# Fetching the chosen token rows by an indexed transfer, and loading part of the last expert's weights ahead

### What does this kernel compute?

```python
def expert_choice_ffn(xn, w_router, w_gate, w_up, w_down):
    B, S, D = xn.shape                      # 1, 512, 1024
    cap = EC_CAPACITY * S // N_EXPERTS      # 64
    aff = jax.nn.softmax((xn @ w_router).astype(jnp.float32), axis=-1)
    g, idx = lax.top_k(aff.swapaxes(1, 2), cap)
    bidx = jnp.arange(B)[:, None, None]
    xs = xn[bidx, idx]
    hid = jax.nn.silu(jnp.einsum('becd,edf->becf', xs, w_gate)) * jnp.einsum('becd,edf->becf', xs, w_up)
    y = jnp.einsum('becf,efd->becd', hid, w_down) * g[..., None].astype(xn.dtype)
    return jnp.zeros_like(xn).at[bidx, idx].add(y)
```

### What was edited?

In the second block's expert stages `xn` is first stored to the DRAM tensor `rows_x` (2 MB). For each pair, four small matmuls of `sel` with the token numbers give a list of 128 tokens; VectorE subtracts one, GpSimd starts an indirect DMA that brings the 128 rows of 4 KB into `xg2`, and TensorE transposes them by 8 transposes into the same banks as before. As `xn` is then no longer read, its area, the area of `xT` and a third one take three halves of the last expert's weights (both halves of gate and the first of up). They are loaded during the routing, after the router's product, after the store of the rows, and after the places are known; slots 0 to 2 are not loaded for the last expert, and the next layer's first loads into them are issued one expert earlier. Further, some semaphores of the first block's small loads are merged, so that their waits cover more loads (not shown), and the tables of places and shares in the second block have new areas. The core of the diff:

```diff
+        kept = [split(c, k=K // 2) for c in (x_sb[:, :], area(0, SLOT_COLS), area(10752, SLOT_COLS))]
+        xg2 = area(9216, 1024)
+        rank2, share2 = area(10240, NE2 * T), area(10240 + NE2 * T, NE2 * T)
+        of_token2 = area(10240 + 2 * NE2 * T, 1).bitcast(I32)
         vals = area(10240, NE1 * T * 4)
         y_rows = split(area(0, 2 * T * D), t=T)
         place = area(10752, 128)
-        gate = area(10880, 128)
...
+        rows2_in = sig("rows2_in", 16 * T)
+        kept_in = [sig(f"kept_in{i}", 16) for i in range(3)]
+        list2_mm, listed2, gathered2, turned2 = (sig(n) for n in ("list2_mm", "listed2", "gathered2", "turned2"))
...
-        PER_SLOT2 = 1 + NE2
+        PER_SLOT2 = [NE2 if s < 3 else 1 + NE2 for s in range(RING)]
...
-                with sp.Fori(1, NE2) as e:
+                sp.wait_ge(lgT2_mm.sem, lgT2_mm.at(1, l))
+                sp.dma_start(kept[0], w_gate2[:, l * NE2 + (NE2 - 1), 0]).then_inc(kept_in[0].sem, 16)
+                sp.wait_ge(rows2_in.sem, rows2_in.at(16 * T, l))
+                sp.dma_start(kept[1], w_gate2[:, l * NE2 + (NE2 - 1), 1]).then_inc(kept_in[1].sem, 16)
+                sp.wait_ge(places2.sem, places2.at(1, l))
+                sp.dma_start(kept[2], w_up2[:, l * NE2 + (NE2 - 1), 0]).then_inc(kept_in[2].sem, 16)
+                with sp.Fori(1, NE2 - 1) as e:
                     for s, (w, part) in enumerate(EXPERT):
                         released(s, l * NE2 + e)
                         load_rows(s, w, l * NE2 + e, part)
+                for s, (w, part) in enumerate(EXPERT):
+                    if s >= 3:
+                        released(s, l * NE2 + (NE2 - 1))
+                        load_rows(s, w, l * NE2 + (NE2 - 1), part)
...
-                    released(s, (l + 1) * NE2)
+                    released(s, l * NE2 + (NE2 - (s < 3)))
...
+                for t in range(T):
+                    pool.wait_ge(fnm["x"].sem, fnm["x"].at(t + 1, l))
+                    pool.nop(nofuse=True)
+                    pool.dma_start(rows_x[t * P:(t + 1) * P, :], xn[:, t, :]).then_inc(rows2_in.sem, 16)
+                pool.wait_ge(rows2_in.sem, rows2_in.at(16 * T, l))
+                pool.nop(nofuse=True)
+
+                def gather2(it):
+
+                    pool.wait_ge(listed2.sem, it + 1)
+                    pool.nop(nofuse=True)
+                    pool.indirect_dma_start(xg2, None, rows_x, bass.IndirectOffsetOnAxis(of_token2, 0),
+                                            bounds_check=S - 1, oob_is_err=False).then_inc(gathered2.sem, 16)
+
+                gather2(l * (NE2 // 2))
+                with pool.Fori(1, NE2 // 2) as pair:
+                    gather2(l * (NE2 // 2) + pair)
...
-            def gather(X, it, part=None):
-
-                pe.wait_ge(X["sel"].sem, X["sel"].at(it + 1))
-                for c in range(K) if part is None else range(4 * part, 4 * part + 4):
-                    mm = product(bank[c // 4][:, c % 4 * P:c % 4 * P + P],
-                                 [(xn[:, t, c * P:(c + 1) * P], sel[:, t, :]) for t in range(T)])
-                if part != 0:
-                    mm.then_inc(X["gath"].sem, 1)
+            def list_rows2(it):
+
+                pe.wait_ge(ex2["sel"].sem, it + 1)
+                product(bank[0][:, 0:1], [(sel[:, t, :], token[:, t:t + 1]) for t in range(T)])\
+                    .then_inc(list2_mm.sem, 1)
+
+            def turn_rows2(it, half):
+
+                if half == 0:
+                    pe.wait_ge(gathered2.sem, (it + 1) * 16)
+                for c in range(4):
+                    k = 4 * half + c
+                    mm = pe.transpose(bank[half][:, c * P:(c + 1) * P], xg2[:, k * P:(k + 1) * P], ident)
+                mm.then_inc(turned2.sem, 1)
...
-                            pe.wait_ge(landed2[s], (l * PER_SLOT2 + pair * 2 + (j + 2)) * 16)
+                            pe.wait_ge(landed2[s], (l * PER_SLOT2[s] + pair * 2 + (j + 2)) * 16)
 
                         for which in range(2):
                             if which and not j and not first:
                                 pe.wait_ge(X["selgT_ok"].sem, X["selgT_ok"].at(it))
+                            if which and not j and not last:
+                                list_rows2(it + 1)
                             for part in range(2):
-                                landed(2 * which + part)
+                                own = last and j and 2 * which + part < len(kept)
+                                if own:
+                                    pe.wait_ge(kept_in[2 * which + part].sem, kept_in[2 * which + part].at(16, l))
+                                    pe.nop(nofuse=True)
+                                else:
+                                    landed(2 * which + part)
                                 wide(bank[2 + which], part, [xs[:, k, C * j:C * j + C] for k in range(K)],
-                                     2 * which).then_inc(X["gu"].sem, 1)
+                                     kept[2 * which + part] if own else krows[2 * which + part]).then_inc(X["gu"].sem, 1)
                         if not j and not first:
                             scatter(X, it - 1, range(T))
                         if j and not last:
-                            gather(X, it + 1, 0)
+                            turn_rows2(it + 1, 0)
                         turn_hidden(X, it * 2 + j, 4)
                         if j:
                             turn_gates(X, it)
                         if not j and not first:
                             scatter(X, it - 1, range(T, 2 * T))
                         if j and not last:
-                            gather(X, it + 1, 1)
+                            turn_rows2(it + 1, 1)
                         pe.wait_ge(X["hT_ok"].sem, X["hT_ok"].at(it * 2 + (j + 1)))
                         if j and not first:
                             pe.wait_ge(X["added"].sem, X["added"].at(it * 8))
                         for part in range(2):
                             landed(4 + part)
                             wide(bank[4 + j], part, [hidT[:, c * P + C * fh:c * P + C * fh + C]
-                                                     for fh in range(2) for c in range(4)], 4)\
+                                                     for fh in range(2) for c in range(4)], krows[4 + part])\
                                 .then_inc(X["dn"].sem, 1)
 
-                gather(ex2, l * (NE2 // 2))
+                list_rows2(l * (NE2 // 2))
+                for half in range(2):
+                    turn_rows2(l * (NE2 // 2), half)
                 pair2(0, first=True)
...
             def take_tokens(X, it, gain):
-                v.wait_ge(X["gath"].sem, X["gath"].at(it + 1))
                 for half in range(2):
+                    v.wait_ge(turned2.sem, it * 2 + (half + 1))
                     ins = v.tensor_tensor(xs[:, 4 * half:4 * half + 4, :], split(bank[half][:, :], k=4),
                                           spread(gain[:, 4 * half:4 * half + 4], 2, P), ALU.mult)
                 ins.then_inc(X["xs"].sem, 1)
 
+            def list2(it):
+
+                v.wait_ge(list2_mm.sem, it + 1)
+                v.nop(nofuse=True)
+                v.tensor_scalar(of_token2, bank[0][:, 0:1], -1.0, None, ALU.add).then_inc(listed2.sem, 1)
+
             def first_pair(X, it, gain):
                 choose(X, it, 0)
+                list2(it)
                 take_tokens(X, it, gain)
...
-                v.tensor_tensor(pairs_of(selg), pairs_of(sel), by_place(gate, e), ALU.mult).then_inc(X["selg"].sem, 1)
+                v.tensor_tensor(pairs_of(selg), pairs_of(sel), by_place(share2, e), ALU.mult).then_inc(X["selg"].sem, 1)
                 if not last:
                     v.wait_ge(X["selg"].sem, X["selg"].at(it + 1))
                     choose(X, it + 1, e + 2)
+                    v.wait_ge(turned2.sem, it * 2 + 2)
+                    list2(it + 1)
```

More of the change, by code:

```diff
@@ L411, in build @@
         x_in = [sig(f"x_or_y_in{q}") for q in range(4)]
-        h_in, base_in, first_in, pos_in = (sig(n) for n in ("h_in", "base_in", "first_in", "pos_in"))
-        sgu_in, ws_in, bsp_in, ln1_in, ln2_in, rt1_in = (
-            sig(n) for n in ("sgu_in", "ws_in", "bsp_in", "ln1_in", "ln2_in", "rt1_in"))
+        h_in, const_in, rows_in = (sig(n) for n in ("h_in", "const_in", "rows_in"))
+        bsp_in, rt1_in = (sig(n) for n in ("bsp_in", "rt1_in"))
         sin_args, rope1, dve1, moved_clear = (sig(n) for n in ("sin_args", "rope1", "dve1", "moved_clear"))
@@ L435, in expert_signals @@
             return {name: sig(f"{name}{n}") for name in (
-                "sel", "selg", "gath", "xs", "gu", "silu", "hid", "hT", "hT_ok", "dn", "selgT", "selgT_ok", "ys",
-                "scat", "added")[:15 if n == 2 else 13] if n == 2 or name not in ("selg", "gath", "selgT", "selgT_ok")}
+                "sel", "selg", "xs", "gu", "silu", "hid", "hT", "hT_ok", "dn", "selgT", "selgT_ok", "ys",
```

(65 more changed lines are left out.)

### What does the profiler show before the change?

The page is one execution under the profiler, slowest core; times in us unless marked ns, Lnnn a source line. Parts: engine busy times, 40 slices in busy tenths (PEclk is TensorE's granted clock), DMA queues, the critical chain, the costliest instruction groups (busy, mean ns, idle before and its releaser), DMA issues.

```text
span 2230.4 us, 23958 instructions
## 1 busy us (share of the span) xinstructions
PE 2013.7 (90%) x8764; PEld 933.4 (42%) x8764; DVE 630.0 (28%) x1239; ACT 410.3 (18%) x846; POOL 233.5 (10%) x288
## 2 busy tenths in 40 slices
PE   8999788887299999599999999799998699999996
PEld 3444343332144544344444443345543344444442
DVE  3124511110542663401111111253644211111112
ACT  1032011111111650111111101212632011011111
POOL 5003011110021150000000000021340000000000
PEclk9999989998699999799999999899999799999998
DMA  9031359999512110299999999522202499999995
GB/s 346 22 142 50 132 219 429 428 422 366 194 46 94 39 34 2 103 429 430 432 431 432 431 432 425 186 72 90 34 2 99 172 430 430 432 431 431 431 432 245
DMA packets 72466, 581.44 MB, mean 261 GB/s; under 512 B 10192, under 2 KB 14352, under 8 KB 39232
## 3 DMA queue, kind: packets, MB, share of 16 engines
q1 hardware_dynamic: 58608, 547.64, 58.8%
q0 software_dynamic: 12688, 28.54, 4.3%
q10 hardware_dynamic: 1088, 4.19, 0.5%
HBM read 572.60 MB, written 12.58 MB: 262 GB/s over the span
## 4 chain that ended last, share of the span: by engine, by line
PE 58%; issue 26%; DMA 9%; DVE 4%; ACT 1%; POOL 1%; SPq 0%; DVEq 0%; POOLq 0%; ACTq 0%
PE bank L805 25%; PE bank L894 14%; DMA ring<-in_w_gate_up 5%; PE bank L887 3%; PE bank L837 3%; PE bank L869 2%; PE bank L928 2%; PE bank L848 2%; PE bank L946 1%; PE bank L824 1%; DMA ring<-in_w_up 1%; DMA arena<-rows_x,arena 1%; PE bank L813 1%; DMA arena<-in_rpb 1%; DVE h L1848 0%
## 5 line engine op out<-in xcount | busy, mean ns | idle before, releaser
L894 PE MATMUL bank<-ring,arena 128*64 128x512 f32 x3072 | 668.4, 593 | 7.0 <-DVE arena L1572 2.9
L894 PEld LDWEIGHTS bank<-ring,arena 128*64 128x64 f32 x3072 | 217.4, 137 | 441.6 <-issue 427.6
L887 PE MATMUL bank<-ring,arena 128*64 128x512 f32 x768 | 184.2, 633 | 36.2 <-DMA ring<-in_w_gate_up 24.7
L805 PE MATMUL bank<-xT_or_o,ring 128*128 128x512 f32 (+1 forms) x480 | 208.2, 592 | 0.0
L805 PE MATMUL bank<-ring,xT_or_o 128*128 128x512 f32 (+1 forms) x512 | 207.7, 566 | 0.0
L1599 DVE TENSOR_TENSOR arena<-arena,bank 128x512 f32<-128x512 f32 x32 | 22.0, 688 | 608.3 <-PE bank L894 608.3
L805 PE MATMUL bank<-arena 128*128 128x128 f32 (+4 forms) x1228 | 175.8, 300 | 5.5 <-DVE arena L1566 4.8
L805 PEld LDWEIGHTS bank<-arena 128*128 128x128 f32 (+1 forms) x1228 | 151.8, 198 | 46.7 <-issue 42.6
L805 PEld LDWEIGHTS bank<-ring,xT_or_o 128*128 128x128 f32 x512 | 97.0, 190 | 107.3 <-issue 90.4
L805 PEld LDWEIGHTS bank<-xT_or_o,ring 128*128 128x128 f32 (+1 forms) x480 | 88.5, 185 | 117.2 <-issue 116.7
L887 PEld LDWEIGHTS bank<-ring,arena 128*64 128x64 f32 x768 | 62.3, 145 | 146.8 <-issue 145.7
(11 more groups left out here) (275 smaller groups left out, 1601.5 us busy)
## 6 DMA issues: line engine op xcount, KB each, us to landing
ring<-in_w_down SPq DMA_DIRECT2D x80, 2048.0 KB, 16.9
ring<-in_w_gate SPq DMA_DIRECT2D x64, 2048.0 KB, 18.4
ring<-in_w_up SPq DMA_DIRECT2D x64, 2048.0 KB, 21.4
ring<-in_w_gate_up SPq DMA_DIRECT2D x32, 2048.0 KB, 20.9
ring<-in_w_in SPq DMA_DIRECT2D x8, 2048.0 KB, 20.6
ring<-in_w_out SPq DMA_DIRECT2D x6, 2048.0 KB, 19.1
arena<-rows_y ACTq DMA_DIRECT2D x4, 1024.0 KB, 8.9
tables<-in_second_const POOLq DMA_DIRECT2D x3, 1248.0 KB, 13.1
```

Of the source, the lines that this page charges most:

```text
L805: mm = pe.matmul(o, lhs, rhs, start=(i == 0), stop=(i == len(pairs) - 1))
L887: mm = pe.matmul(o[C * n:C * n + C, :], lhs, rhs, start=(i == 0), stop=(i == len(pairs) - 1))
L894: mm = pe.matmul(o[C * half:C * half + C, :], lhs[k], krows[s0 + part][:, k - 4 * part, half * 512:(half + 1) * 512], start=(k == 0), stop ...
```

### What were the times without the change?

| | before |
|---|---|
| time, median of 3 | 2228.4 us |
| time of the profiled execution | 2232.1 us |
| span of its profile | 2230.4 us |
| PE busy over the span | 2013.7 us (90%) |
| DVE / ACT / POOL busy | 630.0 / 410.3 / 233.5 us |
| bytes moved by DMA | 581.44 MB |
| mean granted TensorE clock | 0.955 |

### What did the forecast say?

The prediction took the weight stream on full DMA engines, at 431 GB/s, as the bound. Per layer 8.5 us less 5.9 made 2.6 longer, plus 1 to 2 us at the start: both layers 8 us longer, 2236 us, range 2222 to 2246.

### Did it help?

Slower: a run takes 0.78% more time than it did.

The changed kernel takes 2246.6 us (median of 4 runs, 2244.8 to 2250.4) where the kernel before takes 2230.0 us beside it (median of 4, 2227.0 to 2232.4). The ratio is 1.0078 with a 95% interval of 1.0058 to 1.0097. So it is slower by about 17 us.

A forecast was written before the change was run, and what follows sets the result against it.

The forecast's parts named there:

- The direction: Whole kernel: slower by over 0.2%, chance 0.56, against 0.22 for within 0.2% and 0.22 for faster.
- the main cause: Second block's expert stages: row transfers on full DMA engines delay the weight stream 1.2 us a pair, 8.5 us a layer.
- The limit: Second block's experts: weight stream, 58.4 us a pair at 431 GB/s, decides; TensorE's 57.3 us falling to some 52 brings nothing.
- what the three halves loaded early give back: End of each expert stage: the three halves take 14.6 us from the stream, of which only 5.9 us can be used.
- The start of the stage: List, indirect transfer and transposes replace a gather, perhaps at a lower clock: 1 to 2 us on the first slot release.
- The other side: Expert stages: rows fit beside weights at no cost, both layers end some 5 us sooner, about 2219 us; faster: chance 0.22.

### Why was the prediction wrong?

The direction and the main cause were right, and one term of the sum was wrong. 2236 us with a range up to 2246 was forecast, 8 us more than before, and 2246.6 us was measured, 16.6 us more.

**The limit.** The prediction held that the weight stream at 431 GB/s, and not TensorE, decides in the expert stage, so that 24 of 32 products saved in each pair bring nothing. This held. TensorE's busy time fell by 62 us, the DMA share stayed at 1.01, and with seven of eight row transfers of each layer left out the expert stage was still only 1.5 us shorter than before, the halves loaded early included.

**The main cause.** It said that each row transfer (128 rows of 4 KB, 0.52 MB) pushes the stream back by 1.2 us, 8.5 us a layer. This held: with one, eight, or eight doubled transfers a layer the expert stages took 444.0, 452.9 and 461.5 us (8.9 and 8.6 us between them), and the kernel 2228.8, 2246.6 and 2270.1 us. The fetched rows in a full stream are what made the kernel slower: with seven of eight transfers left out it runs level with the kernel before (ratio 0.9998).

**The step that failed: what the three halves loaded early give back.** The prediction said that 5.9 of their 14.6 us a layer can be used, so that a layer's stage gets longer by only 2.6 us. It got longer by 7.6 and 7.3 us. With the three halves put back into the ring the stages were only 0.6 and 1.0 us longer (2250.1 us in all). The error is in the reckoning of the end. It let TensorE begin expert 14's last half of down at the moment that this half had landed, by its estimate at 1358.5 us, and added 27 us. TensorE was not there yet. In the kernel before (start, length and what ran; L928 is the spreading, L894 the matmuls over weights, 16 records to a half):

```profile
...
1352.09 3.70 PE L928 MATMUL bank<-arena 128*128 128x512 f32 x8
...
1356.09 3.60 PE L928 MATMUL bank<-arena 128*128 128x512 f32 x8
1359.62 17.39 PE L894 MATMUL bank<-ring,arena 128*64 128x512 f32 x80
1377.98 3.65 PE L894 MATMUL bank<-ring,arena 128*64 128x512 f32 x16 [0.97 <-DMA ring<-in_w_up]
...
```

Expert 14's up ends at 1352.2, and the spreading of the pair before, 7.5 us, stands ahead of its down. At 1358.5 TensorE still had 1.1 us of spreading and the first half of down, 3.5 us, to do. It ran five halves on end, from 1359.6 to 1377.0, and then waited 1.0 us for the last half of expert 15's up. So of the 39.2 us from 1352.2 to the end of down at 1391.4, 38 were TensorE's own work, and the stream had 1.0 us to give back there and not 5.9. With that number the sum would have been 8.75 (seven times 1.25) less 1.0, 7.8 us a layer, close to the 7.6 and 7.3 us measured.

**Where the halves would have counted.** Given to expert 1, the second of a layer, instead of the last, the same three halves made the kernel 15.2 us faster than the change as it stands (2231.4 us), level with the kernel before. Bytes taken out there let all the loads behind them come sooner; the change took them from the end, where almost nothing but TensorE's own work was left.

**The start of the stage.** For the list, the first transfer and the transposes in the place of a gather 1 to 2 us a layer were set, with a lower clock as a possible reason. From the load of the tables to the first release of a slot it measured 2.0 and 3.7 us more than before. The 3.7 is one execution: the two variants that run the same instructions up to there, with seven transfers left out and with the halves given to expert 1, had 2.1 and 2.0 us in the second layer. In the first layer the first matmul over weights starts only 0.5 us later after the table load, but the first release follows it by 5.3 us where it was 3.8: TensorE had stood idle for 6.65 us until the rows were there, and the first 64 records of matmuls over weights took 15.6 us (8.57 and 7.04) where they took 13.97. The windows 920 to 940 and 940 to 960 us (length, then busy us and records of PE, PEld, DVE, ACT and POOL, granted clock, DMA share, GB/s), first in the kernel before:

```profile
...
920.00:940.00 20.00, 11.36 (x74) 11.18 (x75) 7.29 (x16) 0.00 (x0) 0.00 (x0) 0.62 0.00 1
940.00:960.00 20.00, 17.06 (x83) 6.27 (x83) 3.27 (x5) 1.19 (x2) 0.00 (x0) 1.00 0.68 273
...
```

The same two in the changed kernel:

```profile
...
920.00:940.00 20.00, 6.30 (x28) 5.63 (x28) 6.80 (x16) 0.00 (x0) 1.08 (x1) 0.50 0.54 211
940.00:960.00 20.00, 17.87 (x80) 6.58 (x82) 2.65 (x5) 1.20 (x2) 1.01 (x1) 0.91 0.67 267
...
```

In the changed kernel the whole of the first window was at 0.50, the lower level of 1.2 GHz, and the first matmuls over weights met it still (0.54 from 940 to 944 us, 1.00 after that). In the kernel before, the clock rose while the 32 products of the gather ran (0.59 from 932 to 936 us, 1.00 after that), and all of the second window was at 2.4 GHz. The two levels are also those that the Trainium skill names ("TensorE: Matmul & The Clock Gate", section "Part 1: The HAM clock gate"), and this trace agrees with them.

**The other side.** The strongest way to a faster kernel that the prediction named was that the rows fit beside the weights at no cost. It did not happen: a wait for weights took 25.43 us, and 26.68 where a row transfer came in between.

**What the sum did not have.** Between the layers the changed kernel was 3.3 us shorter than the kernel before, 2.4 of them in VectorE's turn to the next layer (the last section). No term stood for that. With the give-back at 1.0 us and the starts as measured, the forecast would have been about 2250 us; that the miss is no larger is in part luck.

### What carries over to other kernels?

Where the DMA engines are full, work that is moved from TensorE to a transfer is not free: here it cost about its bytes at the stream's rate, and freed TensorE time showed as waiting. Ask which use a buffer for loading ahead is given to: of the two places tried, the second expert was worth far more than the last, and part of that was lost as the ring had no room for what then came sooner. Before a saving at the end of a stream is counted, follow the last consumer's own order of work back from the end, spreading and transposes included, and take the waits that really stand there: here it was 1.0 us.

### What did the runs show of the hardware?

The DMA engines of one core moved 430 to 432 GB/s in each 60 us window from 1020 to 1320 us, with weights alone and with weights and indirect row transfers together. An indirect transfer of 128 rows of 4 KB cost 1.25 us of the stream, 0.52 MB at 420 GB/s, so that its pieces of 4 KB were hardly dearer than the 2 MB loads. The Trainium skill puts the limit of transfers between HBM and SBUF at about 358 GB/s in one place and has 425 GB/s measured with the pair's other core idle ("DMA: Bandwidth & Descriptors", sections "Where 436 GB/s comes from" and "Measured"); in this single-core kernel the measurement, 431 GB/s, stands with the second.

Not expected was a gain between the layers. From the clearing of one small tile behind the first layer's last addition to VectorE's first scaling of the next layer it took 8.5 us in the changed kernel, 8.3 us with seven of eight row transfers left out and 8.2 us with each of them doubled, and 10.8, 10.7 and 10.8 us in the kernel before, with no halves loaded early, and with them given to expert 1. The kernels with the shorter time are those that issue the next layer's first three loads one expert earlier. VectorE's idle time there is put down to "issue", which names no releaser; why it is shorter was not tried by itself and stays open.
